# One level of Strassen's recursion for the query and key projection of the differential heads

## The diff under test

From the third tile on, query and key columns are projected by pairs of tiles: four pairs in the first layer, three in the second (there the context tiles stay single). The inner dimension, the two tiles and the 512 columns are each cut in two, and the Winograd form of Strassen's recursion gives the 2 x 2 blocks by seven products of half the inner dimension and 256 columns, in the order 1, 2, 6, 7, 5, 3, 4. They take the four banks in turn. VectorE forms four sums of weights at the head of the stage, before the first tile is scaled. The four sums of tokens come from GpSimd for the first pair and from VectorE for the others, just behind the combination of the pair ahead. ScalarE copies product 1 out of PSUM; VectorE combines the rest into `nrm`, and squares, roots and scaling then take both tiles at once, from `nrm`. The squares have one buffer in place of two. Transposes are issued at places worked out from a chain of 7 us and 6 us a tile. The sums lie in the tensor of the layer's outputs, which is free in this stage.

```diff
+PAIR_ORDER = (1, 2, 6, 7, 5, 3, 4)
+PAIR_READS = {2: 1, 6: 2, 7: 3, 5: 5, 3: 6, 4: 7}
+
+
+def pair_tokens(hT, t0, t1):
+    return [[hT[:, 4 * kk:4 * kk + 4, t * P:(t + 1) * P] for kk in range(2)] for t in (t0, t1)]
+
+
+def pair_columns(w, h):
+    return [[w[:, 4 * kk:4 * kk + 4, j * h:(j + 1) * h] for j in range(2)] for kk in range(2)]
+
+
+def pair_sums(pr, eng, A, M, done):
+    S = pr.S
+    eng.tensor_tensor(M[0], A[1][0], A[1][1], ALU.add).then_inc(*S["tokens_mixed"].inc())
+    eng.wait_ge(*S["tokens_mixed"](4 * done + 1))
+    eng.tensor_tensor(M[1], M[0], A[0][0], ALU.subtract).then_inc(*S["tokens_mixed"].inc())
+    eng.tensor_tensor(M[2], A[0][0], A[1][0], ALU.subtract).then_inc(*S["tokens_mixed"].inc())
+    eng.wait_ge(*S["tokens_mixed"](4 * done + 2))
+    eng.tensor_tensor(M[3], A[0][1], M[1], ALU.subtract).then_inc(*S["tokens_mixed"].inc())
+
+
...
+def pair_weights_first(pr, dve, B, T, done):
+    S = pr.S
+    dve.tensor_tensor(T[0], B[0][1], B[0][0], ALU.subtract).then_inc(*S["weights_mixed"].inc())
+    dve.wait_ge(*S["weights_mixed"](4 * done + 1))
+    dve.tensor_tensor(T[1], B[1][1], T[0], ALU.subtract).then_inc(*S["weights_mixed"].inc())
+
+
+def pair_weights_last(pr, dve, B, T, done):
+    S = pr.S
+    dve.tensor_tensor(last_weights(B, T), B[1][1], B[0][1], ALU.subtract).then_inc(*S["weights_mixed"].inc())
+    dve.wait_ge(*S["weights_mixed"](4 * done + 2))
+    dve.tensor_tensor(T[2], T[1], B[1][0], ALU.subtract).then_inc(*S["weights_mixed"].inc())
+
+
+def product_read(S, p, x):
+    return S["kept_by_act"](p + 1) if x == 1 else S["combined"](7 * p + PAIR_READS[x])
+
+
+def pair_product(pr, pe, out, x, A, B, M, T, sums, mixed):
+    S = pr.S
+    left, right = {1: (A[0][0], B[0][0]), 2: (A[0][1], B[1][0]), 3: (M[3], B[1][1]), 4: (A[1][1], T[2]),
+                   5: (M[0], T[0]), 6: (M[1], T[1]), 7: (M[2], last_weights(B, T))}[x]
+    if x in (6, 7, 5, 3):
+        pe.wait_ge(*S["tokens_mixed"](4 * sums + {6: 2, 7: 3, 5: 1, 3: 4}[x]))
+    if x in (6, 7, 4):
+        pe.wait_ge(*S["weights_mixed"](4 * mixed + {6: 2, 7: 3, 4: 4}[x]))
+    for k in range(4):
+        mm = pe.matmul(out, left[:, k, :], right[:, k, :], start=(k == 0), stop=(k == 3))
+    mm.then_inc(*S["product_done"].inc())
+
+
...
+def pair_combine(pr, dve, X, p, u, r):
+    S = pr.S
+    done, product = 7 * p, 7 * p
+    dve.wait_ge(*S["kept_by_act"](p + 1))
+    dve.wait_ge(*S["product_done"](product + 2))
+    dve.tensor_tensor(r[0][0], u, X(2), ALU.add).then_inc(*S["combined"].inc())
+    dve.wait_ge(*S["product_done"](product + 3))
+    dve.wait_ge(*S["combined"](done + 1))
+    dve.tensor_tensor(u, u, X(6), ALU.add).then_inc(*S["combined"].inc())
+    dve.wait_ge(*S["product_done"](product + 4))
+    dve.wait_ge(*S["combined"](done + 2))
+    dve.tensor_tensor(r[1][0], u, X(7), ALU.add).then_inc(*S["combined"].inc())
+    dve.wait_ge(*S["product_done"](product + 5))
+    dve.tensor_tensor(r[0][1], u, X(5), ALU.add).then_inc(*S["combined"].inc())
...
+        alone = [t for t in spec["tiles"] if t not in together]
+        units += [("heads", spec, ts) for ts in sorted([(t,) for t in alone] + list(pairs))]
...
-    LAG = 4 if len(banks) == 4 and any(spec["rope"] for spec in plan["heads"]) else 2
-    held = [0] * (nh_units - len(later)) + list(later)
-    turn_at = [n + LAG + extra for (n, spec, t), extra in zip(headed, held)]
-
...
+    uses = [(n, x) for n in range(len(units)) for x in (PAIR_ORDER if n in paired else (None,))]
+    place = {use: q for q, use in enumerate(uses)}
+
+    def bank(n, x=None):
+        return banks[place[n, x] % len(banks)]
+
+    def bank_read(eng, n, x):
+
+        if x is not None:
+            eng.wait_ge(*product_read(S, paired[n], x))
+        elif n < nh_units:
             eng.wait_ge(*S["normed"](n + 1))
         else:
             eng.wait_ge(*S["parts_out"](n - nh_units + 1))
 
...
+        out, free, made = [], 0.0, {n: at for at, n, o in points()}
+        for m, j, t in turned:
+            free = max(free, made[headed[m][0]] + pair["chain"]) + pair["each"]
+            out.append(next(((n, o) for at, n, o in points() if at >= free), (len(units), None)))
+        return out
+
...
+                if n in paired:
+                    i, g = paired[n], mixed_chunks.index(c)
+                    A, B = pair_tokens(hT, *ts), pair_columns(w, spec["n_heads"] * spec["dim"] // 2)
+                    for o, x in enumerate(PAIR_ORDER):
+                        q = place[n, x] - len(banks)
+                        if q >= 0:
+                            bank_read(pe, *uses[q])
+                        pair_product(pr, pe, ps[:, bank(n, x), 0:B[0][0].shape[2]], x, A, B, M[i % len(M)], TW[g], i, g)
...
+            def mix_tokens(i):
+                dve.wait_ge(*S["tokens_mixed"](4 * i))
+                if i >= len(M):
+                    dve.wait_ge(*S["product_done"](7 * (i - len(M)) + 6))
+                pair_sums(pr, dve, pair_tokens(hT, *units[pair_of[i]][2]), M[i % len(M)], i)
+
+            if pair:
+                mix_weights(0)
+            for m, (n, spec, ts) in enumerate(headed):
...
+                if n in paired:
+                    half = w // 4
+                    if m >= 2:
+                        dve.wait_ge(*S["rotated"](turned_by[m - 2]))
+                    pair_combine(pr, dve, lambda x: ps[:, bank(n, x), 0:half], paired[n], u[:, 0:half],
+                                 [[nrm[:, m % 2, j, i * half:(i + 1) * half] for i in range(2)] for j in range(2)])
+                    if pair["by_vector"] and paired[n] + 1 in pair_of:
+                        mix_tokens(paired[n] + 1)
...
+            if pair:
+                mix_tokens(0)
...
+    def sums_in_outputs(sb, V):
+        free = YT[:].rearrange("p k n -> p (k n)")
+        four = lambda at, n: free[:, at:at + 4 * n].rearrange("p (k n) -> p k n", k=4)
+        return {"tokens": [[four(2048 * i + 512 * x, P) for x in range(4)] for i in range(2)], "by_vector": True,
+                "weights": [[four(4096 + 1024 * x, 256) for x in range(4)]], "first": free[:, 8192:8192 + 256], "chain": 7.0, "each": 6.0}
 
     only_k_a = lambda t: (8, 16) if last and t >= XT else (0, 16)
     s, qk, V = project("a", 8, AH * HD, lambda qk, V: {
         "heads": [{"chunk": 0, "dst": qk, "b0": 0, "dim": DIFF_D, "n_heads": 16, "span": only_k_a,
                    "blocks": lambda t: tuple(h // 2 for h in only_k_a(t)),
                    "gain": [(gains[:, 0, 0:DIFF_D], 0, 8), (gains[:, 1, 0:DIFF_D], 8, 16)], "places": twice_place,
-                   "rope": rope_a, "tiles": every}],
-        "copy": {"chunk": 1, "lo": 0, "hi": 256, "dst": V}}, 2 * BANK, True, banks=lambda sb: (0, 1, 6, 7),
-        ahead=lambda sb: 2 if l else BEGUN, later=lambda sb: (1, 2, 2, 2) if last else ())
+                   "rope": rope_a, "tiles": every, "pairs": [(t, t + 1) for t in range(2, len(queries), 2)]}],
+        "copy": {"chunk": 1, "lo": 0, "hi": 256, "dst": V}}, 2 * BANK, True, pair={"width": BANK, "of": sums_in_outputs},
+        banks=lambda sb: (0, 1, 6, 7), ahead=lambda sb: 2 if l else BEGUN)
```

More of the change, by code:

```diff
@@ L596, in stage_project_turned @@
+def stage_project_turned(pr, hT, YT, plan, work, ada=None, gate=None, raw=None, silu=(), sub=None, spare=None, banks=(0, 1), ahead=0, later=(),
+                         pair=None):
     nc, S, ps = pr.nc, pr.S, pr.ps
@@ L598, in stage_project_turned @@
     flat = ps[:].rearrange("p b n -> p (b n)")
-    units = [("heads", spec, t) for spec in plan["heads"] for t in spec["tiles"]]
-    headed = [(n, spec, t) for n, (kind, spec, t) in enumerate(units)]
+    units = []
+    for spec in plan["heads"]:
+        pairs = spec.get("pairs", ())
+        together = [t for p in pairs for t in p]
+        alone = [t for t in spec["tiles"] if t not in together]
+        units += [("heads", spec, ts) for ts in sorted([(t,) for t in alone] + list(pairs))]
+    headed = [(n, spec, ts) for n, (kind, spec, ts) in enumerate(units)]
     nh_units = len(headed)
-    units += [("copy", plan["copy"], t) for t in range(NT)]
+    units += [("copy", plan["copy"], (t,)) for t in range(NT)]
     chunks = 1 + max(spec["chunk"] for kind, spec, what in units)
@@ L621, in turned_blocks, with points, turn_places @@
         return spec["blocks"](t)
+    def points():
+        at, out = 0.0, []
+        for n, (kind, spec, ts) in enumerate(units):
+            if n in paired:
+                for o in range(7):
+                    at += 4 * spec["n_heads"] * spec["dim"] / 2 * 4 / 2400
+                    out.append((at, n, o))
+            else:
+                h0, h1 = span(spec, ts[0]) if kind == "heads" else (spec["lo"], spec["hi"])
+                at += KC * (h1 - h0) * (spec["dim"] if kind == "heads" else 1) * 4 / 2400 if n >= ahead else 0
+                out.append((at, n, None))
+        return out
+    def turn_places():
+        if not pair:
```

(136 more changed lines are left out.)

79 lines of the change are left out of this document (52 added, 27 removed).

## The computation

```python
h = rms_norm(x, norm_g[l]) * (1 + sc[:, None]) + sh[:, None]
hc = rms_norm(ctx, norm_g[l]) * (1 + sc_c) + sh_c
qa, ka, va, ... = split_proj(h @ w_in[l])          # qa, ka, va: 256 columns each
qa = axial_rope(rms_norm(qa.reshape(b, s, A_HEADS, 2, A_DK), diff_q_norm[l]), row, col)
ka = axial_rope(rms_norm(ka.reshape(b, s, A_HEADS, 2, A_DK), diff_k_norm[l]), row, col)
ka_c = rms_norm(ka_c.reshape(b, n_ctx, A_HEADS, 2, A_DK), diff_k_norm[l])
```

## Where the time went without the edit

| | us |
|---|---|
| median of three runs | 3801.7 |
| lowest, highest | 3800.57, 3803.72 |
| span of the profiled execution | 3806.2 |
| TensorE matmuls busy in it | 3666.8 (96%) |
| VectorE busy | 2100.3 (55%) |
| ScalarE busy | 1280.6 (34%) |
| GpSimd busy | 561.5 (15%) |

### Profiler output for the unedited kernel

One profiled execution on the slowest core, in us unless ns is written; L12 is line 12 of the kernel. 1 busy time (PEld: TensorE's weight loads), 2 busy tenths in 40 slices (PEclk: granted clock), 3 DMA queues, 4 the chain that ended last, 5 costly groups with the idle time before them and its releaser, 6 DMA issues. The chain is left out here.

```text
span 3806.2 us, 50783 instructions
## 1 busy us (share of the span) xinstructions
PE 3666.8 (96%) x19376; PEld 2315.7 (61%) x19376; DVE 2100.3 (55%) x4195; ACT 1280.6 (34%) x2434; POOL 561.5 (15%) x747
## 2 busy tenths in 40 slices
PE   7999999999999999899999999999998999999998
PEld 4656556765754655477657455555665687458843
DVE  4377445631675377456416630675458745764565
ACT  3345435522622345345326221674322211001100
POOL 2400140011032400220100310002144100000000
PEclk9999999999999999999999999999999999999999
DMA  5101241001012100110010221000000322542244
GB/s 191 47 21 40 98 147 44 1 17 52 23 63 84 48 27 33 56 34 2 18 51 24 89 72 50 21 2 23 23 23 34 126 83 104 196 177 89 95 181 155
DMA packets 108975, 253.66 MB, mean 67 GB/s; under 512 B 5216, under 2 KB 33888, under 8 KB 108352
## 3 DMA queue, kind: packets, MB, share of 16 engines
q1 hardware_dynamic: 102624, 230.28, 17.2%
q10 hardware_dynamic: 4816, 14.16, 1.0%
q0 software_dynamic: 1296, 5.97, 0.4%
HBM read 223.14 MB, written 27.26 MB: 66 GB/s over the span
## 5 line engine op out<-in xcount | busy, mean ns | idle before, releaser
L707 PE MATMUL ps<-ring,hT 128*128 128x384 f32 (+3 forms) x2160 | 665.2, 465 | 10.2 <-DVE nrm_b L843 2.9
L707 PEld LDWEIGHTS ps<-ring,hT 128*128 128x128 f32 x2160 | 383.7, 193 | 253.4 <-issue 127.7
L1036 PE MATMUL ps<-hT,ring 128*128 128x512 f32 (+1 forms) x640 | 280.2, 551 | 0.0
L1137 DVE TENSOR_REDUCE stat_a<-ps 128x1 f32<-128x1280 f32 (+1 forms) x144 | 190.7, 1366 | 157.7 <-PE ps L984 157.7
L1078 ACT ACTIVATE YT<-ps,stat_a 128x1280 f32<-128x1280 f32 (+1 forms) x144 | 177.4, 1233 | 28.1 <-DVE stat_a L1137 25.4
L2341 PE MATMUL ps<-Wd,const 128*128 128x512 f32 x384 | 185.7, 592 | 0.0
L2231 PE MATMUL ps<-Y 128*128 128x256 f32 x768 | 171.1, 379 | 0.9 <-DVE Y L2216 0.5
L2231 PEld LDWEIGHTS ps<-Y 128*128 128x128 f32 x768 | 145.8, 190 | 21.3 <-issue 1.5
L488 PE MATMUL ps<-ring,hT 128*128 128x512 f32 (+3 forms) x416 | 145.3, 508 | 0.4 <-PEq L1747 0.4
L1007 PEld LDWEIGHTS ps<-const,YT 128*128 128x128 f32 x656 | 73.8, 142 | 114.3 <-issue 92.2
L2360 ACT ACTIVATE hid<-hid 128x1024 f32<-128x1024 f32 x32 | 33.8, 1057 | 318.7 <-DVE hid L2434 318.7
(11 more groups left out here) (503 smaller groups left out, 6916.1 us busy)
## 6 DMA issues: line engine op xcount, KB each, us to landing
ring<-in_w_down SPq DMA_DIRECT2D x32, 2048.0 KB, 7.8
ring<-in_w_up SPq DMA_DIRECT2D x16, 2048.0 KB, 8.0
ring<-in_w_in SPq DMA_DIRECT2D x14, 2048.0 KB, 8.4
adaw_b<-in_w_ada SPq DMA_DIRECT2D x16, 1024.0 KB, 5.2
ring<-in_w_out SPq DMA_DIRECT2D x6, 2048.0 KB, 7.8
ring<-in_w_in SPq DMA_DIRECT2D x6, 1536.0 KB, 7.3
gates<-const SPq DMA_DIRECT2D x32, 256.0 KB, 2.5
x<-res SPq DMA_DIRECT2D x16, 512.0 KB, 3.6
```

The lines of the kernel that those rows point to most:

```text
L707: mm = pe.matmul(ps[:, banks[n % len(banks)], 0:hi - lo], hT[:, k, t * P:(t + 1) * P], w[:, k, lo:hi], start=(k == 0), stop=(k == KC - 1))
L1036: mm = pe.matmul(ps[:, GB, 0:hi - lo], pr.view(i0 + c)[:, k, b % 4 * P:(b % 4 + 1) * P], hT[:, k, lo:hi], start=(k == 0), stop=(k == KC - 1))
L1137: dve.tensor_reduce(st[:, i % 4, m:m + 1], scored_at(i, m), AX, ALU.max, negate=True)\
```

## Forecast, written ahead of the run

TensorE, 96% busy, was taken to set the time, by columns streamed plus new stalls. The terms -11.4 + 9.5 + 1 + 1 gave 0.1 us, no change: 3801.5 us predicted, range 3792 to 3808.

## Timing with the edit

Change in run time: +0.37%.

The kernel with the change takes 3818.98 us (median; 3818.17 to 3820.18), the one before 3803.72 us (3800.57 to 3809.11) beside it: a ratio of 1.0037, 95% interval 1.0026 to 1.0047. It is slower by some 15 us between the medians. The profiled execution's span went from 3806.2 to 3817.8 us, 11.6 more, and it took 3819.83 us by its own timing.

The account below looks back on a forecast made before the run.

Parts of the forecast that it names:

- The gain: Projections on TensorE: seven products of 256 columns take 12.2 us a pair for 13.8, saving 11.4 us over seven pairs.
- The second layer's start: Second layer's first products: PE waits on banks and on VectorE reading product 2; 6, 1.5 and about 2 us lost.
- first two steps: Second layer's start: third product's bank waits for the first tile's normalisation, 6 us lost; fourth product loses 1.5 us more.
- The third step: Second layer's start: VectorE waits for the first tile's rope before reading product 2, costing about 2 us.
- the weight sum: VectorE, before normalising the first tile: four sums of 1024 elements, 1.6 us each beside GpSimd, 6.5 us in all.
- The wait ahead of the third product: Second layer: PE arrives 3.5 us after starting, the bank frees at about 9.5 us; 6 us lost.
- The first layer's start: First layer: PE still has one tile to project, which hides all but about 1 us of the loss.
- All later pairs: The five other pairs, both layers: bank and transpose waits cost some 1 us in all.
- The chain: Later pairs: sums, squares, root and scaling take some 10 us, against 9 to 10 us of PE before a bank is wanted.

## Afterwards

### Why the prediction was wrong

The forecast was no change, 3801.5 us and at most 3808; the kernel came out 0.37% slower. The balance was a gain of 11.4 us by fewer columns, less 9.5 us at the second layer's start, 1 us at the first's and 1 us in all later pairs. (Its rest of 0.1 us makes 3801.8, not 3801.5; that is nothing here.) The gain was right, and all three losses were too small. The step that failed is the last: the later pairs' waits, put at 1 us, came to 9.7 us with the lower clock behind them.

The main cause of the outcome: the block sums that Strassen's recursion needs, on VectorE and GpSimd, make PE wait for longer than the saved columns give back. With the change the two stages took 213.1 us against 199.4 before. With all the sums left out, and products, combination and scaling kept, they took 193.2, and the kernel ran at 0.9983 (0.9974 to 0.9992) of the time before. The sums are thus worth 19.9 us, the seven pairs without them a gain of 6.3. That is about half of what the columns save: even without sums the second layer's stage came out at 92.9 us against 93.2, with 5.2 us of waits for scaled tiles.

- **The gain, put at 1.6 us a pair, 11.4 in all.** Right: products one behind the other start 1.72 us apart, 12.1 us for seven against 13.8 for two tiles, some 12 us for seven pairs.
- **The second layer's start, put at 9.5 us lost.** The mechanism was right in its first two steps: the third product's bank waits for the first tile's scaling behind the weight sums, then the fourth product for the second tile's. The third step, PE waiting some 2 us until VectorE has read product 2 behind the first rope, was not seen: VectorE did wait for the rope, but ended the reading at 1234.06, and PE, at half clock for part of the way, was busy until 1235.07. The size in all was 11.3 us. The term behind it is the weight sum, put at 1.6 us by scaling a 2048-element sum of 3.3 us in proportion. Beside GpSimd's token sums it took 2.2 to 2.3 us, and 1.2 with those left out. The wait ahead of the third product, put at 6 us, was 7.9, and 3.8 without those token sums. The trace of the kernel before had the right price, for another sum of 1024 elements, alone and beside GpSimd:

```profile
1138.79 1.22 DVE L1846 TENSOR_TENSOR res<-res,xt 128x1024 f32<-128x1024 f32 x1
...
1145.10 2.13 POOL L1687 TENSOR_TENSOR out_t<-out_t,YT 128x512 f32<-128x512 f32 x1
1146.14 2.17 DVE L1846 TENSOR_TENSOR res<-res,xt 128x1024 f32<-128x1024 f32 x1
```

- **The first layer's start, put at 1 us lost.** It was 4.1, by the same stretched sums: one tile of 6.9 us in hand does not cover 8.9 us of sums and 3 us of scaling for two tiles in a row.
- **All later pairs, put at 1 us lost.** The step that failed most. The waits here were 8.0 us with 1.7 us of lower clock behind them. The chain was added up on VectorE alone; that its token sums and the rope on GpSimd hold each other up was left out, and so was that GpSimd is nearly full there, as it was before the change (busy for 9.6 to 9.7 of every 10 us from 1250 to 1260 and from 1270 to 1290; before, 8.8 of 9 us from 1269 to 1278). With VectorE's later token sums left out, the stages fell by 9.1 us, and the starts lost the same but for 0.4 us. One wait of 2.7 us is not these sums': it stayed at 2.4 us without them and without any sums, and was 1.2 us before the change.
- **The clock was not in the sum.** It was granted in full in both stages before. After PE's 7.9 us wait it was 0.50 (1.2 GHz of 2.4), and the products behind ran at half pace until it was back. Most of this is hidden. At full clock the fourth product would still have waited for its tile until 1230.58; the two products from there would have taken 16 times 0.216 us and ended at about 1234.0, just as product 2 was read. Product 3 started at 1235.07. From these numbers the clock cost about 1 us at this start, an estimate; it was not measured alone.

Of the 13.7 us these terms give 11.9: 11.3, 4.1, 8.0 and 1.7, less the 12 us saved and the 1.2 us that was waited before as well. The other 1.8 us are not assigned; among them are short gaps while PE starts up behind a wait.

Two other explanations were tried and fell. That only the third product's bank is the trouble: with pairs from the fifth tile on, that wait went, and the first transposes waited 4.0 and 4.6 us for the same late first tile, ratio 1.0026 (whether a later place for these transposes would have saved that run was not tried). That with all pairs kept the transposes are placed too early: placed later, they moved PE's waits to the scaled tiles, up to 7.5 us, ratio 1.0041.

How the two engines meet is seen in the rows. Side by side, VectorE's sums of 1024 took 2.2 to 2.3 us and GpSimd's of 512 as much; with the other's sums left out they took 1.22 and 1.27, which add up to 2.5, a little more than the 2.1 to 2.2 us from one start to the next side by side. They all but take turns. The Trainium skill says so of such operands (SBUF — State Buffer, "Who interferes with whom"): a VectorE instruction with two inputs in SBUF contends with a GpSimd instruction that reads SBUF, and what they contend for is held by one of them at a time, "an exclusive lock". This case agrees, and shows the reverse too: VectorE's combinations, with one input in PSUM, took 0.42 us beside the rope as without it. The change itself moved one more instruction to the side that contends: the scaling of a pair reads `nrm` where that of a tile reads PSUM, and it took up to 2.00 us beside the rope, against 1.22 at the least.

The removals do not add up exactly: without the weight sums the stages took 7.0 us less, without the first pair's token sums 6.5, without the later ones 9.1, and 19.9 without all. The first two stretch each other, so that either alone frees part of the other; and the lower clock behind a wait comes in one profiled execution and not in another, 1.6 us each time. Of the 19.9 us it stays open how much is the sums' own length in the later pairs and how much the hold-up of the rope. The second layer without any sums still waited 5.2 us, for the first tiles' scaling at the start and for the last tiles' at the end, where the kernel before waited 1.2; what would remove that was not tried.

### What to carry to other kernels

When matmul columns are traded for element-wise sums, cost the sums on the engines that run them as if these engines took turns: for each VectorE instruction with both inputs in SBUF, add about one of GpSimd's beside it (1 us more here, where its sum of 512 takes 1.27 alone), for a VectorE sum of 1024 as for one of 2048. Look in the trace for a row of the same size beside the same neighbour before scaling one of another size. Then look at what stands ahead in program order on the engine that frees the banks: here the two stage starts, with four sums ahead of the first tile's scaling, cost PE 15.4 us, more than the 12 us that all pairs saved, and 8.2 us of that went with these sums alone. Where an engine off the critical path is already near its pace, as GpSimd's rope here, extra work on its neighbour becomes a wait of the bottleneck.

### What the runs showed of the hardware

- The hold-up goes by whole instructions, not in proportion. A VectorE sum of 1024 went from 1.22 to 2.2 us beside GpSimd's sums, a factor of 1.8, while the ones of 2048 had taken 3.2 to 3.3 us beside GpSimd's sums of 512, against 2.3 for the first in the same stage before: some 1 us more at either length. Small ones suffer most: VectorE's 16-element root steps took 0.17 us alone and up to 0.65 beside the rope, before the change as well. One of these steps (line 227, a multiplication and an addition of constants) has a single input in SBUF and was held up like the others, so two inputs are not the only case.
- After 7.9 us without matmuls the granted clock was 0.50, and it was back at 1.00 by 1233; after a wait of 2.4 us, followed by 0.9 us of transposes at full clock, a stretch of 3.1 us showed 0.55 on average, and eight instructions took 3.3 us for 1.9. It does not come each time: behind a wait of 2.7 us in the second layer the clock stayed at 1.00 with the change, and 16 instructions took 3.7 us, while in three of the other runs (pairs from the fifth tile on, no weight sums, no token sums of the first pair) they took 5.4 us behind the same wait.
